# Gathering an expert's tokens with the token rows as the stationary side

### What does this kernel compute?

```python
def _moe_swiglu(h, w_r, b_r, e_gate, e_up, e_down):
    logits = (h @ w_r).astype(jnp.float32) + b_r.astype(jnp.float32)
    top_v, top_i = lax.top_k(logits, TOP_K)
    wts = jax.nn.softmax(top_v, axis=-1)
    gate = jnp.sum(jax.nn.one_hot(top_i, N_EXPERTS, dtype=jnp.float32) * wts[..., None], axis=-2)
    gate = gate.astype(h.dtype)
    out = jnp.zeros_like(h)
    for e in range(N_EXPERTS):
        out = out + gate[..., e:e + 1] * _swiglu(h, e_gate[e], e_up[e], e_down[e])
    return out
```

### What was edited?

The token rows become the stationary side and `Psel` the moving one, for each of the eight feature tiles: 48 products of 128 columns, whose result already stands as features by slots. The transposes, the copy to `hidden` and the two semaphore steps between them are gone, and the waits are counted anew.

```diff
     def gather_tokens():
-        for a in range(2):
-            cols = slice(a * 512, a * 512 + 512)
+        for q in range(KT):
+            out = ps[:, 6 + q // 4, (q % 4) * CAP:(q % 4) * CAP + CAP]
             for n in range(3):
                 rows = P if n < 2 else TS
                 for h2 in (h2_hi, h2_lo):
-                    mm = nc.tensor.matmul(ps[:, 6 + a, :], Psel[0:rows, n, :], h2[0:rows, n, cols],
+                    mm = nc.tensor.matmul(out, h2[0:rows, n, q * P:q * P + P], Psel[0:rows, n, :],
                                           start=n == 0 and h2 is h2_hi, stop=n == 2 and h2 is h2_lo)
-        mm.then_inc(ex_pe.sem, 1)
-
-    def turn_gathered():
-        for q in range(KT):
-            mm = nc.tensor.transpose(ps[:, 6 + q // 4, (q % 4) * CAP:(q % 4) * CAP + CAP],
-                                     hidden[:, q * P:q * P + P], ident)
         mm.then_inc(ex_pe.sem, 1)
...
         gather_tokens()
-        pe.wait_ge(ex_act.sem, 1)
-        turn_gathered()
...
                 mm.then_inc(chunk_done, 1)
-                if m == 0:
-                    pe.wait_ge(ex_act.sem, ex_act.at("gathered", t))
-                    turn_gathered()
...
-    def gathered_scalar():
-        nc.scalar.activation(hidden[:, 0:D].rearrange("p (a b) -> p a b", a=2), ps[:, 6:8, :],
-                             ACT.Copy).then_inc(ex_act.sem, 1)
...
             turned_scalar(act, 2, t)
-            act.wait_ge(ex_pe.sem, ex_pe.at("gathered", t))
-            gathered_scalar()
             turned_scalar(act, 3, t)
             expert_hi(act, 10, t)
             expert_out_scalar(act, 0, t)
             expert_hi(act, 11, t)
-            act.wait_ge(ex_pe.sem, ex_pe.at("gathered_turned", t))
+            act.wait_ge(ex_pe.sem, ex_pe.at("gathered", t))
             tokens_hi_scalar()
```

More of the change, by code:

```diff
@@ L2250, in program @@
     EX0 = 2
-    ex_pe = Steps(sem("expert_pe"), ["scatterA", "scatterB", "turned", "gathered", "gathered_turned"], EX0)
+    EX1 = 1
+    ex_pe = Steps(sem("expert_pe"), ["scatterA", "scatterB", "turned", "gathered"], EX1)
     ex_dve = Steps(sem("expert_dve"), ["accA", "accB", "select", "xg_lo"], EX0)
-    ex_act = Steps(sem("expert_act"), ["PT", "gathered", "xg_hi"], EX0)
+    ex_act = Steps(sem("expert_act"), ["PT", "xg_hi"], EX1)
     silu_e, hid_e = sem("expert_silu"), sem("expert_hidden")
@@ L2502, in body @@
         def body(e, t):
-            pe.wait_ge(ex_act.sem, 3 * t + EX0)
+            pe.wait_ge(ex_act.sem, 2 * t + EX1)
             pe.wait_ge(ex_dve.sem, 4 * t + EX0)
@@ L2566, in expert_tensor @@
         pe.wait_ge(last_ye, 2)
-        pe.wait_ge(ex_act.sem, EX0)
+        pe.wait_ge(ex_act.sem, EX1)
         scatter_tensor(0, last_pe)
@@ L2597, in expert_scalar @@
         act.wait_ge(rt_dve.sem, rt_dve.at("rounds"))
-        gathered_scalar()
-        act.wait_ge(ex_pe.sem, 2)
         tokens_hi_scalar()
@@ L2679, in expert_vector @@
         dve.drain().then_inc(ye_lo_done, 4)
-        tokens_lo_vector(dve, EX0)
+        tokens_lo_vector(dve, EX1)
         dve.wait_ge(ye_zero, 1)
```

### What does the profiler show before the change?

How to read it: one execution, slowest core, us unless ns; L and a number is a source line. 1 busy time by engine, 2 the same in 40 slices (tenths; PEclk the granted TensorE clock), 3 DMA queues, 4 the chain that set the end, 5 groups by cost and what they waited for, 6 DMA issues and landing times.

```text
span 1534.7 us, 31354 instructions
## 1 busy us (share of the span) xinstructions
PE 1378.1 (90%) x13001; PEld 1228.0 (80%) x13001; DVE 921.7 (60%) x1201; ACT 633.7 (41%) x694; POOL 151.3 (10%) x116
## 2 busy tenths in 40 slices
PE   5799799667787889999989989978999999999996
PEld 3688554355676679999979989967999999999996
DVE  0565734452424355453655586675788788788886
ACT  1444223320221133233222153344767767767762
POOL 0000034000000000001642030530000000000000
PEclk9899989866867989999989999997999999999996
DMA  7566699514124435444435342435788887888882
GB/s 266 209 235 232 227 385 394 203 71 187 53 94 156 148 136 193 138 158 162 149 108 189 135 127 83 164 125 184 292 315 298 308 324 294 308 310 303 303 300 106
DMA packets 48996, 321.27 MB, mean 209 GB/s; under 512 B 6064, under 2 KB 6208, under 8 KB 19904
## 3 DMA queue, kind: packets, MB, share of 16 engines
q1 hardware_dynamic: 41760, 292.32, 52.4%
q0 software_dynamic: 7136, 27.47, 4.8%
HBM read 315.38 MB, written 4.39 MB: 208 GB/s over the span
## 4 chain that ended last, share of the span: by engine, by line
PE 72%; issue 11%; DVE 7%; DMA 4%; ACT 4%; POOL 1%; DVEq 1%; SPq 0%; POOLq 0%; ACTq 0%
PE ps L341 35%; PE ps L2514 4%; PE ps L2515 4%; PE ps L2516 4%; PE ps L353 2%; PE ps L2465 2%; PE ps L503 2%; PE ps L1645 1%; PE ps L735 1%; ACT wexp L330 1%; DMA ring<-in_w_mod 1%; PE ps L1653 1%; PE ps L1074 1%; PE ps L1750 1%; DVE hT L2645 1%
## 5 line engine op out<-in xcount | busy, mean ns | idle before, releaser
L2434 DVE TENSOR_TENSOR wexp<-ring,wexp 128x2816 fp32r<-128x2816 f32 x98 | 302.9, 3091 | 66.2 <-ACT wexp L330 66.0
L330 ACT ACTIVATE wexp<-ring 128x2816 fp32r<-128x2816 f32 x98 | 250.2, 2553 | 25.9 <-PE ps L2516 25.2
L341 PE MATMUL ps<-hx_hi,wsplit 128*128 128x320 f32 x1088 | 252.0, 315 | 5.4 <-DVE hx_lo L686 2.6
L341 PEld LDWEIGHTS ps<-hx_hi,wsplit 128*128 128x128 f32 x1088 | 186.2, 190 | 14.3 <-issue 9.6
L2514 PE MATMUL ps<-wexp,xg_hi 128*128 128x352 f32 x512 | 168.5, 329 | 2.7 <-DVE xg_lo L2650 2.7
L341 PE MATMUL ps<-hx_lo,wsplit 128*128 128x320 f32 x544 | 169.5, 312 | 0.0
L330 ACT ACTIVATE wsplit<-ring 128x2048 fp32r<-128x2048 f32 (+1 forms) x60 | 119.7, 1995 | 120.0 <-PE ps L341 69.7
L2515 PE MATMUL ps<-wexp,xg_hi 128*128 128x352 f32 x512 | 165.0, 322 | 0.0
L2516 PE MATMUL ps<-wexp,xg_lo 128*128 128x352 f32 x512 | 164.9, 322 | 0.0
L341 PE MATMUL ps<-wexp,he_hi 128*128 128x256 f32 x704 | 128.6, 285 | 0.0
L320 POOL TENSOR_TENSOR wsplit<-ring,wsplit 128x2048 fp32r<-128x2048 f32 (+1 forms) x16 | 85.0, 5313 | 347.4 <-ACT wsplit L330 347.4
(11 more groups left out here) (408 smaller groups left out, 2516.4 us busy)
## 6 DMA issues: line engine op xcount, KB each, us to landing
ring<-in_exp_w SPq DMA_DIRECT2D x100, 1408.0 KB, 6.8
ring<-in_w_mod SPq DMA_DIRECT2D x48, 1024.0 KB, 7.7
ring<-in_ffn_gu SPq DMA_DIRECT2D x22, 1024.0 KB, 4.9
arena<-in_cache_k SPq DMA_DIRECT2D x64, 256.0 KB, 5.8
arena<-in_cache_v POOLq DMA_DIRECT2D x64, 256.0 KB, 5.7
ring<-in_w_in_o SPq DMA_DIRECT2D x16, 1024.0 KB, 4.9
ring<-in_w_in_e SPq DMA_DIRECT2D x13, 1024.0 KB, 5.4
ring<-in_ffn_down SPq DMA_DIRECT2D x8, 1408.0 KB, 6.0
```

The costliest lines, as they stand in the source:

```text
L330: return nc.scalar.activation(out, in_, ACT.Copy)
L341: mm = nc.tensor.matmul(out, u, v, start=first and p == 0, stop=last and p == 2)
L2434: eng.tensor_tensor(lo, ring[:, expert_slot(j), :], hi.bitcast(F32), ALU.subtract).then_inc(lo_exp, 1)
```

### How fast was the old version?

| | before |
|---|---|
| time, median of three runs | 1533.62 us |
| span of the profiled execution | 1534.7 us |
| TensorE (PE) busy | 1378.1 us, 90% |
| VectorE (DVE) busy | 921.7 us, 60% |
| ScalarE (ACT) busy | 633.7 us, 41% |
| mean granted TensorE clock | 0.922 of full speed |
| gather products (L2465), nine gathers | 108 records |
| transposes of gathered rows (L2471), nine times eight | 72 records, median 0.273 us |
| copy of gathered rows (ACT, L2574), one expert | 1.03 us |

### What happened to the run time?

Slower: a run takes 3.8% more time than it did.

| | before | after |
|---|---|---|
| time, median of four runs | 1533.94 us | 1592.93 us (1589.57 to 1594.23) |
| ratio to before, 95% interval | | 1.0375 [1.0358, 1.0392] |
| span of the profiled execution | 1534.7 us | 1587.6 us (its time: 1589.57 us) |
| TensorE (PE) busy | 1378.1 us | 1434.5 us |
| ScalarE (ACT) busy | 633.7 us | 625.4 us |

A forecast was written before the change was run, and what follows sets the result against it. TensorE was taken to bound the expert stage. Per expert 8.4 us added less 4.25 us removed, about 4 us, 32 us for eight, with an estimated 3 us at the first gather, gave 1567 us, range 1543 to 1602 us.

The forecast's parts named there:

- TensorE bounds the stage, and the copy is off the path: Expert stage: chain of waits stays on TensorE; ScalarE's copy of gathered rows is on it once, ahead of the first expert.
- A short product's step is set by its weight load, 0.115 us: New gather: each 128-column product steps at its weight load's pace, 0.115 us, so 5.5 us for 48.
- Changes of row count, 15 of them at 0.2 us, 2.9 us a gather: New gather: switching between 128 and 64 rows exposes the next load, 0.2 us a change; 15 or 16 changes, 2.9 us.
- About 8.4 us a gather, 4 us more an expert: Each expert: 5.5 us of products plus 2.9 us of row changes, less 4.25 us removed; 32 us for eight.
- the 4.25 us removed: Taken off each expert's chain: the old gather of 12 products, 3.38 us, and the eight transposes, 0.87 us.
- The first gather, 3 us more: First gather, at half pace before (6.36 us): the longer gather outweighs the saved 1.03 us copy by an estimated 3 us.
- The range, 1543 to 1602 us: Whole kernel: predicted time 1567 us, between 1543 and 1602 us; slower by over 0.2% given 0.84.
- a dearer short product: New gather, the risk above: a short rounded product dearer than a 256-column one, 0.2 us a step, about 1600 us.
- The way to the faster side: Rival: short products 0.06 us, row changes free, gather 2.9 us instead of 4.25, first gather gives 3 us back: 1520 us.

### Why was the prediction right in direction and range, and 26 us short?

The kernel got 59.0 us slower (1533.94 to 1592.93 us), because a gather of 48 short products is bound by its 48 weight loads and by changes between products of 128 and of 64 rows, and because in that gather TensorE's clock falls to half level and takes the unchanged work behind it along. The clock alone costs 3.4 us an expert, 27 us in all. With the same products dealt out among the down products it stayed at 1.00 and the kernel took 1563.71 us, 29 us less.

- **TensorE bounds the stage, and the copy is off the path.** Right. With the transposes and the copy gone and the gather left wide, the kernel took 1521.64 us, 13 us under before, of which the two chains show 11: about 1 us an expert, little more than the eight transposes (0.87 us), and 3 us at the first gather.
- **A short product's step is set by its weight load, 0.115 us.** Right: 0.11 us measured. With 64 moving columns in place of 128 the step stayed at 0.11 us, with 64 stationary columns in place of 128 it fell to 0.06 us. The Trainium skill, in "TensorE: Matmul & The Clock Gate", section "LDWEIGHTS (loading the stationary operand)", puts a load at its columns divided by 1.2, in ns, whatever its rows; an estimate from that is 107 ns for 128 columns and 53 ns for 64. At full clock the traces agree within 0.01 us, and also in that the rows do not matter: 64 rows by 128 columns step 0.11 us as well.
- **Changes of row count, 15 of them at 0.2 us, 2.9 us a gather.** Right in kind, a little high: at full clock a gather is 7.7 us with the changes and 5.45 us with the products of one row count together, 2.2 us less.
- **About 8.4 us a gather, 4 us more an expert.** At full clock that was near: 7.7 us, 3.4 us more than the 4.25 us removed. (By its own terms the sum is 4.15 us an expert and 33 us for eight, not 32.) But the sum priced every product at full clock, and this is the step that failed: it had no term for the clock. The granted clock went from 1.00 to 0.50 part of the way through the new gather. That cost 1.5 us in the gather (9.22 against 7.7), 0.35 us in the three transposes of the hidden rows behind it and 1.6 us in the down products (17.4 against 15.85), 3.4 us an expert, as much again as the products' own price.
- **The first gather, 3 us more.** 3.9 us measured; it ran at half clock before and after.
- **The range, 1543 to 1602 us.** It held, but its upper end had been put there for a dearer short product (0.2 us a step, about 1600 us). At full clock like products stepped 0.11 us; 0.21 us is their step at half clock. That the range reached far enough for the fall of the clock is luck.
- **The way to the faster side** (products at 0.06 us and no cost of row changes, 1520 us) fails at the load: 0.06 us was seen only with half of the stationary columns.

A profile's row of busy time gave no sign of this: TensorE counts as busy for 9.56 of the 9.56 us of a gather in which its clock fell. The Trainium skill, in "TensorE: Matmul & The Clock Gate", section "What's actually happening", says that a gate sets the clock by how busy the array has been. The trace agrees in the two levels seen, 1.00 and 0.50; no run here shows what the gate goes by.

From the first gather to the last down product the kernel after took 523.1 us, and with the wide gather and no turn 453.7 us. The 69 us between them divide as follows: 27 us are the clock, 18 us the row changes (2.2 us an expert), 17 us the loads (5.45 us a gather with like rows together, against 3.38 us), and 7 us the first gather (13.34 against 6.36 us).

### What carries over to other kernels?

When the sides of a product are swapped, count the weight loads and not only the multiplications: here a product whose moving side was no wider than its stationary one ran at the pace of its loads, and the transposes saved have to pay for that. Then ask what a stretch of such products does to TensorE's clock, and price the unchanged work behind it at that clock too. Where such products are needed, keep those of one row count together, or deal them out among wide ones: here the first gave back 45 us and the second 29 us of 59.

### What did the runs show of the hardware that was not expected?

- The clock fell with TensorE back to back at work. In the kernel after, with 48 products of 0.11 us and 16 changes of row count in a gather, it fell in all eight experts; with all but two of these changes gone (5.45 us of gather) in three of eight; with products dealt out among wide ones in none; with loads of half the columns (5.05 us of gather) in none. With half the moving columns and the loads as they were, the clock fell in all eight too. Which property of the gather brings the fall on is not shown beyond this.
- At half clock the step of a load-bound product nearly doubled as well, from 0.11 to 0.21 us, with 64 moving columns as with 128: the weight load slows with the array.
- In these traces weight loads were hidden behind the product ahead where both had the same number of rows, and not where it changed. Between 128 and 64 rows the step was 0.20 us, and the one behind it 0.16 to 0.17 us, instead of 0.11 us.
